# Mean of squares on PE with ones as weights; a written-out top-k search with selections under attention

## The edit

The search's loop is written out, with another form of deciding a bit; the selections of tiles 2 and 3 stay ahead of attention and those of tiles 4 to 8 are cut into four parts each and placed between the steps of prompt attention. The second gather of the cache goes to buffers of its own and waits for the fifth tile of attention only, and the loads of `w_out` wait for other counts. The norms sum the squares on PE with a full matrix of ones (1/D) as weights, so that every partition has the mean; ACT takes the root of it from PSUM, and DVE the reciprocal of all 1,056 columns. In the first and third norm DVE makes part of the squares and adds pairs; in the fourth PE takes all eight blocks of squares.

```diff
-SUMS = [7, 14, 21, 29]
 SQ1 = 5640
+NORM_BANKS = ((0, 1, 2), (4, 5, 6), (0, 1, 2), (4, 5, 7))
+ACT_SQUARES = ((0, 2, 4, 6, 7), tuple(range(DT)), (0, 2, 4, 6, 7), tuple(range(DT)))
+SQ_ACT, SQ_DVE = (0, 5, 13, 18), (0, 4, 9, 13)
...
+def norm_chunks(n, samples=True):
+    a, b, c = NORM_BANKS[n]
+    return ((a, 0, 512), (b, 512, 1024)) + (((c, SEQ, TOK),) if samples else ())
+def pe_mean(pe, m, n, d, first=False, last=False, samples=True):
+    src = square_at(m, n, d)
+    for bank, at, end in norm_chunks(n, samples):
+        ins = pe.matmul(m.ps[:, bank, 0:end - at], m.ones, src[:, at:end], start=first, stop=last)
+    return ins
 def pe_norm(pe, m, s, n):
-    acc = square_at(m, n, 0)
-    pe.wait_ge(s["dve_sq"], SUMS[n])
-    for t in range(TT):
-        rows = tile_rows(t)
-        last = pe.matmul(m.ps[0:rows, 3, t:t + 1], acc[:, t * P:t * P + rows], m.ones[:, 0:1], start=True, stop=True)
+    pe.wait_ge(s["sq_ready"], SQ_ACT[n] + 1)
+    pe_mean(pe, m, n, 0, first=True)
+    for k, d in enumerate((1, 2, 4, 6)):
+        pe.wait_ge(s["dve_sq"], SQ_DVE[n] + k + 1)
+        last = pe_mean(pe, m, n, d, last=(d == 6))
     last.then_inc(s["pe_norm"], 1)
-    pe.wait_ge(s["dve_diag"], n + 1)
-    for t in range(TT):
-        rows = tile_rows(t)
-        last = pe.matmul(m.ps[:, t // 4, (t % 4) * P:(t % 4) * P + rows], m.all_ones[0:rows, :], diagonal_at(m, t), start=True, stop=True)
+def pe_norm_out(pe, m, s):
+    pe.wait_ge(s["dve_sq"], SQ_DVE[1] + 5)
+    pe_mean(pe, m, 1, 0, first=True)
+    for d in (6, 7):
+        pe.wait_ge(s["sq_ready"], SQ_ACT[1] + d + 1)
+        last = pe_mean(pe, m, 1, d, last=(d == 7))
+    last.then_inc(s["pe_norm"], 1)
...
+def pe_norm_block(pe, m, s, d):
+    pe.wait_ge(s["sq_ready"], SQ_ACT[3] + d + 1)
+    return pe_mean(pe, m, 3, d, first=(d == 0), last=(d == DT - 1), samples=False)
+def pe_norm_samples(pe, m, s):
+    pe.wait_ge(s["sq_ready"], SQ_ACT[3] + DT + 1)
+    for d in range(DT):
+        last = pe.matmul(m.ps[:, NORM_BANKS[3][2], 0:NS], m.ones, m.hT[:, d, SEQ:TOK], start=(d == 0), stop=(d == DT - 1))
     last.then_inc(s["pe_norm"], 1)
...
-    for d in range(DT):
+    for k, d in enumerate(ACT_SQUARES[n]):
         if ready:
             ready(d)
         if n == 1 and d >= 4:
-            act.wait_ge(s["dve_sq"], SUMS[0] + d - 3)
+            act.wait_ge(s["dve_sq"], SQ_DVE[1] + min(d - 3, 5))
         cols = slice(0, SEQ if n == 3 else TOK)
-        ch.mark(act.activation(square_at(m, n, d)[:, cols], m.xT[:, d, cols], ACT.Square), s["sq_ready"], n * DT + d + 1)
+        ch.mark(act.activation(square_at(m, n, d)[:, cols], m.xT[:, d, cols], ACT.Square), s["sq_ready"], SQ_ACT[n] + k + 1)
     if n == 3:
         ready(DT)
-        ch.mark(act.activation(m.hT[:, :, SEQ:TOK], m.xT[:, :, SEQ:TOK], ACT.Square), s["sq_ready"], 4 * DT + 1)
-    act.wait_ge(s["pe_norm"], 2 * n + 1)
-    if n:
-        act.wait_ge(s["dve_diag"], n)
-    ch.go(act.activation(m.root[:, 0:TT - 1], m.ps[:, 3, 0:TT - 1], ACT.Sqrt, bias=m.eps))
-    ch.mark(act.activation(m.root[0:NS, TT - 1:TT], m.ps[0:NS, 3, TT - 1:TT], ACT.Sqrt, bias=m.eps[0:NS]), s["act_norm"], 2 * n + 1)
-    ch.join()
-    act.wait_ge(s["pe_norm"], 2 * n + 2)
-    ch.go(act.activation(m.rstd[:, 0:SEQ], m.ps[:, 0:2, :].rearrange("p b e -> p (b e)"), ACT.Copy))
-    ch.mark(act.activation(m.rstd[:, SEQ:TOK], m.ps[:, 2, 0:NS], ACT.Copy), s["act_norm"], 2 * n + 2)
+        ch.mark(act.activation(m.hT[:, :, SEQ:TOK], m.xT[:, :, SEQ:TOK], ACT.Square), s["sq_ready"], SQ_ACT[3] + DT + 1)
+    ch(act.activation(m.root[:, 0:1], m.eps, ACT.Sqrt))
+    act.wait_ge(s["pe_norm"], n + 1)
+    a, b, c = NORM_BANKS[n]
+    ch.mark(act.activation(m.rstd[:, 0:512], m.ps[:, a, :], ACT.Sqrt, bias=m.eps), s["act_norm"], 2 * n + 1)
+    ch.go(act.activation(m.rstd[:, 512:SEQ], m.ps[:, b, :], ACT.Sqrt, bias=m.eps))
+    ch.mark(act.activation(m.rstd[:, SEQ:TOK], m.ps[:, c, 0:NS], ACT.Sqrt, bias=m.eps), s["act_norm"], 2 * n + 2)
     ch.join()
     for d in range(DT):
...
+    acc = square_at(m, n, 0)
+    dve.wait_ge(s["sq_ready"], SQ_ACT[n] + d + 1)
+    ch.mark(dve.tensor_tensor(acc, acc, square_at(m, n, d), ALU.add), s["dve_sq"], SQ_DVE[n] + d)
+def dve_squares(dve, ch, m, s, n):
+    def square(d):
+        return dve.tensor_tensor(m.hT[:, d], m.xT[:, d], m.xT[:, d], ALU.mult)
+    def pair(d, squared, count):
+        dve.wait_ge(s["sq_ready"], SQ_ACT[n] + squared)
+        ch.mark(dve.tensor_tensor(m.hT[:, d], m.hT[:, d], m.hT[:, d + 1], ALU.add), s["dve_sq"], SQ_DVE[n] + count)
+    ch.mark(square(1), s["dve_sq"], SQ_DVE[n] + 1)
+    ch(square(3))
+    pair(2, 2, 2)
+    ch(square(5))
+    pair(4, 3, 3)
+    pair(6, 5, 4)
+def dve_norm(dve, ch, m, s, n, shift, gain):
+    for k, cols in ((1, slice(0, 512)), (2, slice(512, TOK))):
+        dve.wait_ge(s["act_norm"], 2 * n + k)
+        ins = dve.reciprocal(m.rstd[:, cols], m.rstd[:, cols])
+        if k == 1:
             ch.go(ins)
         else:
-            ch.mark(ins, s["dve_diag"], n + 1)
-    ch.join()
-    dve.wait_ge(s["act_norm"], 2 * n + 2)
+            ch(ins)
     for d in range(DT):
...
     for i in range(2, ON_ACT):
         ch.go(dve.tensor_scalar(junk_at(m, i), mask_at(m, i), cand[:, i - 2:i - 1], None, ALU.is_lt, ALU.add, accum_out=v.cnt[:, i - 2:i - 1]))
-    ch.join()
+    if n:
+        following = 1 << (30 - n) if n < 31 else 0
+        ch.go(dve.tensor_scalar(v.ahead, v.cand[:, 0:7], (1 << (31 - n)) | following, None, ALU.bitwise_xor))
     dve.wait_ge(s["pe_cnt"], n + 1)
     ch.go(dve.tensor_scalar(v.sel[:, 6:7], m.ps[:, 0, 0:1], float(KEEP), None, ALU.is_ge))
+    ch.join()
     dve.wait_ge(s["act_cnt"], n + 1)
     ch(dve.tensor_tensor(v.sel[:, 0:6], v.cnt[:, 0:6], v.bound, ALU.is_le))
-    ch(dve.tensor_scalar(v.sel[:, 0:7], v.sel[:, 0:7], 31, 31, ALU.logical_shift_left, ALU.arith_shift_right))
...
-def decide_bit(dve, ch, m, s, v, n, bit, following):
-    ch.mark(dve.scalar_tensor_tensor(v.cand[:, 0:7], v.cur[:, 0:7], bit, v.flip[:, 0:7], ALU.bitwise_or, ALU.bitwise_xor), s["dve_cand"], n + 1)
-    ch.go(dve.tensor_scalar(following, bit, 1, None, ALU.logical_shift_right))
-    count_all(dve, ch, m, s, v, n)
-    ch(dve.scalar_tensor_tensor(v.cur[:, 0:7], v.sel[:, 0:7], bit, v.cur[:, 0:7], ALU.bitwise_and, ALU.bitwise_or))
...
     ch.mark(dve.memset(v.cand, 0), s["dve_cand"], 1)
     count_all(dve, ch, m, s, v, 0)
-    ch(dve.tensor_scalar(v.cur[:, 0:7], v.sel[:, 0:7], -(1 << 31), None, ALU.bitwise_and))
-    ch(dve.tensor_scalar(v.flip[:, 0:7], v.sel[:, 0:7], 0x7FFFFFFF, -1, ALU.bitwise_and, ALU.bitwise_xor))
-    bits = v.bit[:, 0:1], v.bit[:, 1:2]
-    with dve.Fori(0, 15) as i:
-        start = ch.enter(i, 16)
-        for k in range(2):
-            decide_bit(dve, ch, m, s, v, i * 2 + (k + 1), bits[k], bits[1 - k])
-        ch.leave(start, 16, 15)
-    decide_bit(dve, ch, m, s, v, 31, bits[0], bits[1])
-    ch(dve.tensor_tensor(v.cand[:, 0:7], v.cur[:, 0:7], v.flip[:, 0:7], ALU.bitwise_xor))
+    ch(dve.tensor_scalar(v.ahead, v.sel[:, 0:7], -1.0, None, ALU.add))
+    ch.mark(dve.tensor_scalar(v.cand[:, 0:7], v.ahead, 1 << 30, None, ALU.bitwise_xor), s["dve_cand"], 2)
+    for n in range(1, ROUNDS):
+        count_all(dve, ch, m, s, v, n)
+        ins = dve.scalar_tensor_tensor(v.cand[:, 0:7], v.sel[:, 0:7], 31 - n, v.ahead, ALU.logical_shift_left, ALU.bitwise_xor)
+        if n < ROUNDS - 1:
+            ch.mark(ins, s["dve_cand"], n + 2)
+        else:
+            ch(ins)
...
-    for i in range(2, TT):
-        sample = i == TT - 1
-        sc = v.iss if sample else mask_at(m, i)
-        width = SEGW if sample else P * (i + 1)
-        t = thr[:, i - 2:i - 1]
-        eq, cum = m.at(SEL_EQ, width), m.at(SEL_CUM, width)
-        need = v.cnt[:, 7:8]
+    for i in (2, 3):
+        for part in range(4):
+            select_mask(dve, ch, m, s, i, part)
+def select_mask(dve, ch, m, s, i, part):
+    v = index_views(m)
+    sample = i == TT - 1
+    sc = v.iss if sample else mask_at(m, i)
+    width = SEGW if sample else P * (i + 1)
+    t = v.cand.bitcast(F32)[:, i - 2:i - 1]
+    eq, cum = m.at(SEL_EQ, width), m.rstd[:, 0:width]
+    need = v.cnt[:, 7:8]
+    if part == 0:
         if sample:
             ch(dve.tensor_scalar(need, v.part[:, 2:3], -1.0, float(KEEP), ALU.mult, ALU.add))
         else:
             ch(dve.tensor_scalar(cum, sc, t, None, ALU.is_gt, ALU.add, accum_out=need))
             ch(dve.tensor_scalar(need, need, -1.0, float(KEEP), ALU.mult, ALU.add))
         ch(dve.tensor_scalar(eq, sc, t, None, ALU.is_equal))
+    if part == 1:
         ch(dve.tensor_tensor_scan(cum, v.one.to_broadcast([P, width]), eq, v.part[:, 3:4] if sample else 0.0, ALU.mult, ALU.add))
+    if part == 2:
         ch(dve.scalar_tensor_tensor(eq, cum, need, eq, ALU.is_le, ALU.mult))
+    if part == 3:
         ch(dve.scalar_tensor_tensor(cum, sc, t, eq, ALU.is_gt, ALU.add))
         if sample:
...
```

(86 more changed lines are left out.)

## The program it belongs to

```python
h = rms_norm(x, p['g_mix'][layer]) * (1 + sc1) + sh1      # x / sqrt(mean(x * x) + eps), times the gain
...
x = x + g1 * y
h = rms_norm(x, p['g_ffn'][layer]) * (1 + sc2) + sh2
x = x + g2 * hier_moe(h, ...)

def block(args):                                           # sparse attention, per block of queries
    qb, qib, wib, pb = args
    sc = indexer_scores(qib, wib, ki_all)
    sc = jnp.where(k_pos[None, None, :] <= pb[None, :, None], sc, -jnp.inf)
    _, idx = lax.top_k(sc, n_keep)                         # n_keep = 256
    k_sel, v_sel = gather_kv(idx)
    return sparse_attend(qb, k_sel, v_sel, idx <= pb[None, :, None])
```

## The kernel as it stood

| | |
|---|---|
| time, median of 3 runs | 2301.22 us (2296.34 to 2301.26) |
| profiled execution: time / span | 2304.09 us / 2302.4 us |
| mean granted clock of PE | 0.837 |
| busy in the span: PE / DVE / ACT | 1723.1 (75%) / 1071.1 (47%) / 629.3 us (27%) |
| 690 to 851 us, the search | DVE busy 135.98 us, ACT 102.62, DMA share 0.73, granted clock 0.59 |
| 872 to 916 us, the selections | DVE busy 41.68 us, PE 0.55 |
| 916 to 1052 us, prompt attention | PE busy 127.34 us, DVE 98.65, ACT 87.45, granted clock 0.94 |
| 1052 to 1199 us, sample attention | PE busy 111.51 us, DMA share 0.72 |

### Profiler output for the unedited kernel

How to read it: one execution, slowest core, us unless ns; L and a number is a source line. 1 busy time by engine, 2 the same in 40 slices (tenths; PEclk the granted TensorE clock), 3 DMA queues, 4 the chain that set the end, 5 groups by cost and what they waited for, 6 DMA issues and landing times.

```text
span 2302.4 us, 28445 instructions
## 1 busy us (share of the span) xinstructions
PE 1723.1 (75%) x9013; PEld 894.2 (39%) x9014; DVE 1071.1 (47%) x2310; ACT 629.3 (27%) x976; POOL 233.8 (10%) x365
## 2 busy tenths in 40 slices
PE   2499997456875550997879967999963556999984
PEld 2264553344331110565546533333323223333324
DVE  2501224893637898773211262333325954333325
ACT  1301121002535660662220141212112322211212
POOL 0000000000130000002420002110011002111003
PEclk9699998667996565998789977999975767999995
DMA  5400001001136760005750027976642008887536
GB/s 209 163 0 2 4 6 30 9 8 27 37 110 251 269 220 27 1 2 184 256 188 0 2 87 272 306 252 219 200 159 73 4 2 289 305 288 253 183 126 226
DMA packets 128452, 302.29 MB, mean 131 GB/s; under 512 B 29245, under 2 KB 71737, under 8 KB 122185
## 3 DMA queue, kind: packets, MB, share of 16 engines
q1 hardware_dynamic: 86033, 148.29, 19.5%
q0 software_dynamic: 35392, 127.38, 16.1%
q10 hardware_dynamic: 6912, 25.17, 2.7%
HBM read 457.97 MB, written 40.20 MB: 216 GB/s over the span
## 4 chain that ended last, share of the span: by engine, by line
PE 42%; DVE 12%; DMA 5%; issue 3%; ACT 2%; POOL 1%; DVEq 0%; POOLq 0%; SPq 0%; ACTq 0%
PE ps L2047 14%; PE ps L2061 7%; PE ps L1759 5%; PE ps L2032 2%; DMA arena<-y_rows,slots 2%; DMA arena<-in_w_up_dram 1%; PE ps L1640 1%; PE ps L1989 1%; PE ps L1698 1%; PE ps L1650 1%; PE ps L1672 1%; DVE arena L2572 1%; DVE arena L1420 1%; DVE hT L564 1%; PE ps L2038 1%
## 5 line engine op out<-in xcount | busy, mean ns | idle before, releaser
L2047 PE MATMUL ps<-arena,hT 128*64 x768 | 345.4, 603 | 22.3 <-DVE arena L2287 16.8
L2048 PE MATMUL ps<-arena,hT 128*64 128x512 f32 x768 | 345.5, 603 | 0.0
L2287 DVE COPY arena<-arena 128x4096 f32 x48 | 110.1, 2294 | 249.9 <-PE ps L2048 224.4
L2047 PEld LDWEIGHTS ps<-arena,hT 128*64 128x64 f32 x768 | 102.5, 138 | 226.4 <-issue 226.4
L2061 PE MATMUL ps<-arena,hT 128*64 x384 | 179.7, 612 | 5.9 <-DVE arena L2295 5.9
L2062 PE MATMUL ps<-arena,hT 128*64 128x512 f32 x384 | 179.7, 612 | 0.0
L437 PE MATMUL ps<-arena,hT 128*128 128x512 f32 (+5 forms) x576 | 172.9, 462 | 1.2 <-ACT arena L522 1.2
L437 PEld LDWEIGHTS ps<-arena,hT 128*128 128x128 f32 (+1 forms) x576 | 93.6, 183 | 75.4 <-issue 70.4
L1759 PE MATMUL ps<-hT,arena 128*128 128x352 f32 x384 | 116.9, 468 | 2.6 <-DMA arena<-in_w_out_dram 2.6
L1403 ACT ACTIVATE arena<-arena,ints 128x768 f32<-128x768 f32 (+2 forms) x96 | 99.1, 1033 | 59.0 <-DVE ints L1450 46.8
L2048 PEld LDWEIGHTS ps<-arena,hT 128*64 128x64 f32 x768 | 102.6, 139 | 0.0
(11 more groups left out here) (473 smaller groups left out, 2924.4 us busy)
## 6 DMA issues: line engine op xcount, KB each, us to landing
arena<-in_w_gate_dram SPq DMA_DIRECT2D x48, 1024.0 KB
arena<-in_w_up_dram SPq DMA_DIRECT2D x48, 1024.0 KB
arena<-in_w_down_dram SPq DMA_DIRECT2D x48, 1024.0 KB
arena<-in_w_gate_dram POOLq DMA_DIRECT2D x48, 1024.0 KB
arena<-in_w_up_dram POOLq DMA_DIRECT2D x48, 1024.0 KB
arena<-in_w_down_dram POOLq DMA_DIRECT2D x48, 1024.0 KB
arena<-in_w_ada_dram SPq DMA_DIRECT2D x40, 1024.0 KB, 5.0
y_rows<-hT ACTq DMA_DIRECT2D x48, 512.0 KB, 6.1
```

Source lines behind the costliest of these rows:

```text
L2047: pe.matmul(ps[0:HP, 2 + k % 2, :], v.xt[:, k % 2, d, 0:HP], v.wa[:, bass.ds(slot + d * 512, 512)], start=(d == 0), stop=(d == DT - 1))
L2048: last = pe.matmul(ps[HP:P, 2 + k % 2, :], v.xt[:, k % 2, d, HP:P], v.wf[:, d * 512:d * 512 + 512], start=(d == 0), stop=(d == DT - 1))
L2287: mark(dve.tensor_copy(v.wf[:, 0:4096], v.wb[:, bass.ds(slot, 4096)]), s["dve_cg"], nth(i, k, 1) + base)
```

## Expected

DVE was taken to bound search and selections, PE and DVE prompt attention, gathers the sample attention's start, and a DVE, PE and ACT chain each norm; 18 + 21 + 14 + 22 = 75 us gave 2226 us, range 2203 to 2250.

## Measured

Change in run time: -2.7%.

The changed kernel takes 2241.53 us (median of 3 runs, 2229.31 to 2242.72), against 2301.22 us: the ratio is 0.9731, 95% interval 0.9676 to 0.9787. The profiled execution has a span of 2241.0 us (before 2302.4 us) with a mean granted clock of 0.86 (before 0.837).

The account below looks back on a forecast made before the run.

Parts of the forecast that it names:

- four terms: Gains forecast across the kernel: search 18 us, selections moved into attention 21 net, gathers 14, norms 22 net.
- The search, forecast 18 us: Search rounds: the written-out form puts one operation between selection shift and next candidate, saving 0.6 us over 31 rounds.
- its own two readings: Search: from selection shift to next candidate, 0.92 us in a round meeting the loop's end, about half in the other.
- Binding by the loads of `w_ada`: Search, part of the slower case: it stays bound by its loads of w_ada, DMA being busy 73% there.
- The selections, forecast 34 us less 13 us: Selections of tiles 4 to 8 leave the path, 34 us; of their 32 us DVE work 13 come back in attention.
- this spill: Prompt attention: selection work coming back as added time, estimated at 13 us; its size was named a more likely miss.
- The gathers, forecast 14 us: Sample attention: second cache gather lands during attention, earlier w_out load may save more, later gathers still pace; 14 us.
- its 13.55 us for a wait: Start of sample attention: the 13.55 us wait for the second cache gather goes.
- The norms, forecast 22 us: Four norms: squares on PE and root from PSUM save about 45 us, reciprocals give back 23; 22 us net.
- the gross gain, 45 us: Four norms: about 45 us saved if the reciprocal were as cheap as a copy.
- 4 us for all that precedes the reciprocal in norm two: Norm two: squares on PE and a root straight from PSUM leave about 4 us of 16 us.
- the slower way: Selections stall attention by 32 us, w_ada loads bind search, reciprocals cost over 15 us each: about 2310 us; slower 0.02.

## Afterwards

### Why the prediction was right in its total, and where its terms missed

The prediction was 2226 us (2203 to 2250) by four terms, and 2241.53 us were measured. The terms summed to 75 us, and the spans of the two traces differ by 61.4 us. Three of the four places gave the time for the reason that the prediction had, the sample attention mostly for another one; no term had the right size, and misses of both signs partly cancelled. (Norms are counted one to four; a step is one of the 32 of prompt attention.)

**Main cause of the outcome.** The kernel is 60 us faster because three chains got shorter: the search by 22.8 us, the four norms by 14.9 us, and the stretch from step 28 to the product with `w_out` by 9.8 us, mainly at the start and end of the sample attention; and because moving selections of five tiles under attention gave 35.5 us and took back 25.7 us, 9.8 us net. The rest, 4.1 us, lies in the two MoE stretches (3.0 us) and the product with `w_out` (1.1 us), which the change doesn't touch and which differ by more than that between executions of the other kernels.

**The search, forecast 18 us, 22.8 us measured.** A round fell from 4.61 us (mean of two) to 3.87 us, since one operation follows the comparison and no loop ends between rounds: 0.74 us over 31 rounds. With the loop put back alone the stretch was 22.9 us longer. The rate was taken too low, 0.6 us, although its own two readings (0.92 us, and about half of it) average 0.7 us; and that a small shift of 0.15 us between the candidate and the next count would leave the path too wasn't counted. Binding by the loads of `w_ada` did not come: the DMA share rose from 0.72 to 0.83, but DVE waited for PE in two of the rounds only, 5.0 us in all, as before (5.5 us). The whole kernel lost only about 10 us with the loop back (2251.76 us): its search began 2.2 us earlier, steps 0 to 27 of attention took 5.3 us less (steps 8 to 27 at a granted clock of 1.00 in place of 0.95), and the second MoE was 4.5 us shorter. Why these differ is open.

**The selections, forecast 34 us less 13 us, 35.5 us less 25.7 us measured. This is the step that failed**: that of 32 us of work on DVE only 13 would come back, so that DVE's idle time in attention would take in 19 us. The prediction reasoned from 99 busy us in 136 us of the whole attention. But the pieces stand in steps 8 to 27 only, where DVE was busy 64.51 of 83.93 us. Its 19.4 us of idle time there would just have done, had all of it been usable; 8.2 us were. With the pieces DVE is busy 97.83 of 108.99 us, and of the 11.2 us that stay idle 6.5 us are waits for PE (14.8 us before) and the other 4.7 us the gaps between 205 instructions. So 33.3 us of work came in, the idle time gave up 8.2 us, and the stretch grew by the other 25.1 us. With all selections put ahead of attention again and nothing else changed it is 83.93 us, and the kernel 2247.76 us. With the pieces cut in two, and 2.35 us more work, it was 110.2 us. So DVE, busy 90% of the stretch, sets its length, and it's the sum of its work that counts more than the order. The prediction named this spill as a likely miss, but not its size.

**The gathers, forecast 14 us, 9.8 us measured, mostly by another cause, so that the term came near is in part luck.** The prediction laid the gain to the second gather, which may now run under attention, and took its 13.55 us for a wait. That was the transfer's own time in the chain; PE stood idle for 8.07 us of it. With that gather alone put back behind attention the stretch took 171.1 us, against 177.6 us before and 167.8 us in the changed kernel, so 3.3 of the 9.8 us are the early gather's; PE waited 0.84 us for the keys, and the kernel took 2239.48 us (2241.53 us changed). What changed besides is the load of `w_out`: 2 MB of it used to be issued 0.7 us ahead of the gather, and now wait for the first chunks. In the 20 us around the gather the queue of `w_out` took 48.7% of the DMA engines' time and the gathers' queue 41.7%, and a part of the gather landed 13.6 us after its issue (median); with `w_out` behind it, 6.5 us. That makes the load the likely cause of the other 6.5 us, but it was not put back alone. The last load of `w_out` also starts earlier, 16 us ahead of its product in place of 11.5, and isn't waited for any more (2.6 us before). The waits for the cache's values grew from 5.7 to 9.4 us, as forecast in kind: later gathers pace the stage.

**The norms, forecast 22 us, 14.9 us measured** (16.0 us in their stretches, of which 1.1 us is the product with `w_out` ahead of norm two, 116.65 us before and 115.57 us after). With the norms of before put back alone their stretches were 14.5 us longer. The reciprocal was sized rightly: 6.9 us was the estimate from two small ones that differ by two columns, and 6.78 us is measured; a copy of the same columns takes 0.87 us, where the prediction had 1.1 us and no row for it. With copies in its place norms two to four were 5.5 us shorter each and norm one at least 6.4 us, about 23 us in all, and the kernel took 2218.98 us, 22.6 us less. The Trainium skill, "VectorE: DVE Perf Modes", in the walkthrough of the 8-slice pipeline, says that the reciprocal is an iterative division with a repeat count of 8. The traces agree that it takes many times a simple operation, 3,353 ns for 512 columns against 427 ns for a copy of them, 7.9 times as long; they don't show the count, since against the comparisons of the selections, which cost 1.03 ns a column (1,279 ns for 1,024 and 1,147 ns for 896), its 6.5 ns a column are 6.3 times. What was too high is the gross gain, 45 us; it was about 38 us (14.9 and the 23 us of the reciprocals). The prediction had 4 us for all that precedes the reciprocal in norm two; there the sums on PE alone take 5.75 us and the first root 0.70 us, and with copies 7.93 us were left of the norm. In the pooling mixer PE, whose products used to run beside DVE's longer work, now carries both its products and the squares' sums on the chain, as these lines of the changed kernel's chain of waits show (L2583 the products, L332 the sums):

```profile
1760.08 7.10 PE ps L2583 x16
1767.18 3.43 PE ps L332 x8
1770.61 7.10 PE ps L2583 x16
1777.71 3.43 PE ps L332 x8
1781.15 6.87 PE ps L2583 x16
```

**The sum.** The measured time lies in the range, 15.5 us over the likeliest. Three terms were too high by 22.5 us together (selections 11.2, gathers 4.2, norms 7.1), the search was 4.8 us too low, and 4.1 us came from stretches that the change doesn't touch: without these two the total would have missed by more. Of the slower way that the prediction named, one part nearly came: attention was held up by 25.7 of the 32 us. The reciprocals took 6.8 us and not 15, and the search wasn't bound by its loads. The 2310 us put on that way follow from its terms, with 15 us a reciprocal, only if the gathers' 14 us are lost too, which it doesn't say; with them it comes to about 2296 us.

### What to carry to other kernels

Before work is moved under another stage, look at the idle time of the engine in just the steps that take it in, and ask what it is made of: gaps between small dependent operations can't be filled, and waits for another engine only in part. Here 8.2 of 19.4 idle us were usable. An operation of few columns tells nothing of its cost at full width by its duration, but two of them with different widths do. When a transfer is late, look also at what was issued just ahead of it: with the gather where it had been and a large load moved behind it, the wait went from 8.07 to 0.84 us.

### What the runs showed of the hardware

- A reciprocal on DVE takes 3,353 ns for 128x512 and 3,495 ns for 128x544 in float32, where the copies of those shapes take 427 and 444 ns.
- The end of a counted loop on DVE cost 0.45 us (0.48 us between two decision operations where it stood, 0.03 us where it didn't; the kernel's own semaphore bookkeeping for a turn is in it). Rounds with it took 4.84 us, without it 4.38 us.
- With the same 97.83 us of work on DVE, steps 8 to 27 of attention took 105.3 us at a granted clock of 1.00, 107.2 us at 0.98 and 108.6 to 109.0 us at 0.95: a stretch that DVE sets still depends on PE's clock, as DVE waits for PE's transposes in places (5.8 us at 0.95, 2.1 us at 1.00).
- An indirect gather whose parts landed 13.6 us after issue (median) beside 2 MB of another load landed them in 6.5 us without it, in the 20 and 14 us around it.
